# A hybrid decoder layer on eight cores: two elementwise products moved to GpSimd, with new orders on all engines

### What does this kernel compute?

```python
shift, scale, gate = jnp.split(jax.nn.silu(c) @ w_ada + b_ada, 3, axis=-1)
h = rms_norm(x, norm_g) * (1.0 + scale[:, None, :]) + shift[:, None, :]
xl, gl, q, k, v, ga = jnp.split(h @ w_in, cuts, axis=-1)

xl = causal_depthwise_conv(xl, conv_w, conv_b)
y_lru = rg_lru(xl, lru_wa, lru_ba, lru_wi, lru_bi, lru_lambda) * jax.nn.silu(gl)
# rg_lru: r, i = sigmoid(block-diagonal products of xl + bias)
#   log_a = -8 * r * softplus(-lam);  a = exp(log_a)
#   b = sqrt(1 - exp(2 * log_a)) * (i * xl)        (the root is 1 at the first step)
#   scan: h[t] = a[t] * h[t-1] + b[t]

# 8 heads of 64; q and k are RMS-normalised per head; blocks of 256 keys; each query
# sees its own block causally and the 3 past blocks with the largest q . mean(k)
y_att = moba_attention(q, k, v).reshape(B, S, D_ATTN) * jax.nn.silu(ga)

y = jnp.concatenate([y_lru, y_att], axis=-1) @ w_out
out = x + gate[:, None, :] * y
```

### What does the change do?

The gate product of a unit goes from VectorE to GpSimd (step "fy") and reads its operand from a new tile FO with two halves in place of the shared OT. In the recurrence, exp of twice the exponent (32 on ScalarE) becomes AA * AA (step "a2", 32 on GpSimd). The second sequence's gate row G1 loses its tile and lies in the second half of YL until it is stored. The five strings of orders are new; they also hold the new steps. The strings themselves are left out here, but for the beginning of GpSimd's.

```diff
 POOL_ORDER = (
-    "aaaaffbcbcbcbcbcbcedabcaddbcaaddbcabcbcdbcabcdbdacdbcabcddabcdbcbcbcdbacbcedbcbcddaadadbcdbcabdcbcbcdbbaccdbcdad"
+    "aaaafbcbcbcbcbcbcdadebcdagghhbcadagfdghbdachbcbcgbcdbchgdabcgghabcdagdgbhcdbcadhgbbccbcdgabbccbedcgbcgdhgdaghadg"
...
-    pool = [row("xl"), ss, row("rx", q_), [("tri", H, G0[H + 1] - 1) for H in range(64)], [("ones", 0, 0), ("ones", 0, 1)], [("wg", 0, 0), ("wo", 0, 0)]]
+    pool = [row("xl"), ss, row("rx", q_), [("tri", H, G0[H + 1] - 1) for H in range(64)], [("ones", 0, 0), ("ones", 0, 1)], [("wg", 0, 0), ("wo", 0, 0)],
+            [("fy", 0, H) for H in range(64)], row("a2")]
...
+    FO = sb("FO", [128, 2, 256], F32)
...
-    G1 = sb("G1", [128, 1024], F32)
...
+    G1 = YL[:, 1, :, :].rearrange("p a b -> p (a b)").bitcast(F32)
...
             elif k == "gx":
...
-                w.wait_ge(a_lru, ("aa", n, i))
-                e.activation(L["MM"], L["MM"], AF.Exp, bias=sm(S_HC2 + i), scale=sm(S_HC2 + i)) \
-                    .then_inc(a_lru.sem, a_lru.tick(("a2", n, i)))
             elif k == "sq":
-                w.wait_ge(a_lru, ("a2", n, i * 2 + 1))
+                w.wait_ge(g_a2, (n, i * 2))
+                w.wait_ge(g_a2, (n, i * 2 + 1))
...
             elif k == "zl":
...
+                if n == 1:
+                    w.wait_ge(st_g1, 0)
...
             elif k == "zg":
                 w.wait_ge(a_w, m)
                 if n:
-                    w.wait_ge(d_y, n * 8 - 1 if i >= 2 else n * 8 - 5)
+                    w.wait_ge(g_y, n * 8 - 1 if i >= 2 else n * 8 - 5)
...
             elif k == "fin":
...
-                w.wait_ge(d_y, H - 2)
+                w.wait_ge(d_ob, H - 2)
                 e.reciprocal(rd.rearrange("p (a d) -> p a d", d=1), ov[:, :, 64:65]).then_inc(d_y.sem, d_y.tick((H, 0)))
                 w.wait_ge(d_y, (H, 0))
-                w.wait_ge(*ot_read)
-                e.tensor_tensor(OT[:, 0:256].rearrange("p (a d) -> p a d", d=64), ov[:, :, 0:64], bcast(rd, [[1, 4], [0, 64]]),
+                w.wait_ge(g_y, H - 2)
+                e.tensor_tensor(FO[:, H % 2, :].rearrange("p (a d) -> p a d", d=64), ov[:, :, 0:64], bcast(rd, [[1, 4], [0, 64]]),
                                 ALU.mult).then_inc(d_ob.sem, d_ob.tick(H))
-                w.wait_ge(d_ob, H)
-                w.wait_ge(d_w, wn("zg", B // 2, (B % 2) * 2 + 1))
-                w.wait_ge(ld_y[hp], B - 1)
-                e.tensor_tensor(Y[:, hp, :, :], OT[:, 0:256].rearrange("p (q d) -> p q d", q=2),
-                                GA[:, (B % 2) * 2:(B % 2) * 2 + 2, hp * 128:(hp + 1) * 128], ALU.mult) \
-                    .then_inc(d_y.sem, d_y.tick(H))
-                ot_read = (d_y, H)
...
+            elif k == "a2":
+                L = LS[i % 2]
+                w.wait_ge(a_lru, ("aa", n, i))
+                e.tensor_tensor(L["MM"], L["AA"], L["AA"], ALU.mult).then_inc(g_a2.sem, g_a2.tick((n, i)))
+            elif k == "fy":
+                H, hp, B = i, i % 4, i // 4
+                w.wait_ge(d_ob, H)
+                w.wait_ge(d_w, wn("zg", B // 2, (B % 2) * 2 + 1))
+                w.wait_ge(ld_y[hp], B - 1)
+                e.tensor_tensor(Y[:, hp, :, :], FO[:, H % 2, :].rearrange("p (q d) -> p q d", q=2),
+                                GA[:, (B % 2) * 2:(B % 2) * 2 + 2, hp * 128:(hp + 1) * 128], ALU.mult) \
+                    .then_inc(g_y.sem, g_y.tick(H))
...
             elif k == "yd":
...
-                w.wait_ge(d_y, i)
+                w.wait_ge(g_y, i)
```

More of the change, by code:

```diff
@@ L80 @@
 PE_ORDER = (
[L81 to L90, removed]
@@ L91 @@
-ACT_ORDER = (
[L92 to L97, removed]
@@ L98 @@
-DVE_ORDER = (
[L99 to L105, removed]
+    "bbabbdcchchhicchihicidhcidoieohdefpifpjjolkepkelggchrgbgfibjoofroopdkbppbdloocchcjrhkophplicrhfifcdijdphkoopilgj"
@@ new lines @@
+    "qicpehpoogkppqlcigoohqqgpfiejoocpqqkoolpphfpeqeciodhoopjpcplkopohcoipqhcfdphioopcicdphpoohjicpdhoopiickoplophgpi"
+    "oopeipfpmoojeppooqpqnpkoogpoqlppqfoogepgoopjeooppfpopccphoochpdioopmkjplpoofdhpnoopqpkoolipcpicoophqppooqfpdphio"
+    "ocpcoophqhpooipjpoopckoohppiidpooipjpmoopglpoopqooppnqpkpoofgppooqlppoogppooqppooqeepooqppqpoofpoopgpojpoompkpoo"
+    "pjpoopepoolpepookpnpoopqoppfoopcpooplhopopgppooigooppggeppoofpoopcpoopjhopcpkoocppolqipjhpoofkloochppqihpoofpcqp"
+    "oophjpoopqpplooiicpidpoohdkjeicdhodkeepicqpoohfqpldcocphqqfijpiphoockdhdlcigpphoojickploophcieoopphqqiffdijppgoo"
@@ new lines @@
+    "qlqgpkeoogepqcppoohjeoppidooplcpoopqkchpooqhpopqicpchpoofhdpooiipcchpoojpicphfihpoocpkdplhoojieidiooppkmfflpqqnp"
+    "googooppgpqpooeoopgppjoopepooepqpcdfhoopmljpkcoopqoonhpcppiodpoolqhppkocpoohipqpcpooqpiioochpdhfppioocppoojcphko"
+    "ophilopgopjpoopiiepoopkmlopdppooqopnqoopfpepoopqppoojopfooppqpoomplkpoopopepoopgpoopqpoopqpojnopopoppolpoopkpoqp"
+    "oopqooppgepopopoopgpoopoppooppopoopqpoopoppoopoppoopqpoopoppooppopopoqppqqqqq")
+ACT_ORDER = (
+    "aaaaaacbbbbbbcbmcmdcdeeggmihjdhdfijfbkffeamamgemchmjcimbbabghjibkemebmcgchiafgjmmbdmmfhijbafmkfmeadmgbmhimeajdmd"
+    "bmcmgmbimhjbmkbemcmbmbacmgmbcmmbhimmfmmdjemmgdmmalhmjmfmkiammedffmgmmmdembabmbmcmmhgimmecjmmlhimmjbbmmkmmecmmbab"
+    "mmmmgmmbhjmmcmmgmmfimmmmlhmmejammfimmfmmkmdmdmmammemmfmgmmmmhmmgdmimdmmhmmjmlaemmbmmimmjfmmkfmmfafmmedmmbmmgmbhm"
+    "jbmimagmmeihjbmmkmmebmmgmmimmbacmchgjdbcachjddmmbkemibcbmmaegmmbhjccibfmgmbhimmjbdmmakeecgfamifmhdmfjdmbmgmdmacm"
+    "mibmmhjbmkmmbbammecmbmbmgmbaemmbhjcimgdmcmhjmeeiklfmmammffmmdmmfmmdgmdbcmemigmhbmmmlmbmcmijmhmbmjmbmmkbmmcmmebmg"
+    "mbhmmmifmgmmjdmhmmjcimmmlkmmmmdemmmgmmemmmmmhidmmjfmmmmmglmmmmmmmhijmmkmmmmfmmdfmmmmmmmmmmmmmmmmmmmmmmmm")
@@ new lines @@
+DVE_ORDER = (
+    "jjbbccbcbcaddddfgfgfhgfghfhgbbhfghfhglliishsmminllckinckfgjuoskdkjhdbpbqccmusddjopfsgfqfbmugghicfgunnhoopfqhsmjg"
+    "phqikstihfmbsglcnkijtjhfbgkcttokphbnlsqcmfttsgeeltolhfpqbgsmfgcnhftsgofpghnofhqfjjbggcshmfgphhfigsnkhqhlsrmlttbs"
+    "ickttopbjncoqklskeelpfmsgbfqijgfihrmgsithhcjfsfntgotnjphogqpfbfsggtiimhcjfgsqhhhrsktmtbsknjtknttcoollspittqbpqks"
+    "mcrsmlelesbtfcghknskkobkjnplioqfcgmpsjjqffthbgnmcnfgtghsoopjfqtpgmthhqhfbgscnlhfmgeelslbhftgscotsnjpfgfqstthhgbm"
+    "osjfgpqchfgkshmfgsnhiflsgntthjbcjophqomkibttckplqskeltfgsemhlsibnftcsfggthtnjjfgifosgibphhcffgqshfgmgbhopfiigqhm"
+    "slhhrcttsiknjonopbktckqlspieklesltijmqfigrftsgmfhjjtgsfhgnntfthhgfsogopqhpfqmgfsghnikimhhilsrtnitsoopjqlptsmtrsk"
+    "nltjqtmststopknlskopqqstststttttt")
@@ L106 @@
 POOL_ORDER = (
-    "aaaaffbcbcbcbcbcbcedabcaddbcaaddbcabcbcdbcabcdbdacdbcabcddabcdbcbcbcdbacbcedbcbcddaadadbcdbcabdcbcbcdbbaccdbcdad"
-    "dadddbcddabcbcdbbccadbcabcdbcdddabcdbadbccbcbdcdbcabcdadbcadbdcbcbcbdcbacdbcbcdbcadadddbcbcdbcdbbccdbcbcbcdddddd"
-    "dddd")
+    "aaaafbcbcbcbcbcbcdadebcdagghhbcadagfdghbdachbcbcgbcdbchgdabcgghabcdagdgbhcdbcadhgbbccbcdgabbccbedcgbcgdhgdaghadg"
+    "dbcgdbagcbcdhhgbcdbcabcbcdbcggddahhggddagddgghgabchdadbchbacghdbcgbcgbcdabcdgbchhdgdabgdbccdgbcdahbcggbdgcdhbcgg"
@@ L110 @@
+    "bacdagdbcdhggadhbcbdcbcgbacgdbcbacdbcgbchhgdagddggbcdbcgdbcghhbcdbcgbcdbbccdgghhdgdgddhggdhgdgdgdgdg")
 SP_ORDER = (
-    "faaaaaccceaebcfabcdabedecccbaccccacddabbeecadebccbadeacdebbcaccdabecccdbacecdecddcceaabbedcaccdbbaceccdcaecfcdeb"
-    "aceccbbabdaecdeadbeccccadbaeccbbdedeccccdeccddcceedccedceccdccedeccdedd")
+    "aaaacfaebfcccaeccacbdacdeebcbadebaacccccbdeaccddbbeeadacbccaedcdebccccedeadbabbcccdaecaeacdbecdcbebaccacfdedbbcc"
+    "cacedaeccbbdeadbccadeeccabcadebbcdcccdeecccccddedccceeccddeccecdeccdedd")
@@ L266, in build_program @@
         sig("d_" + k) for k in ("con", "par", "w", "vv", "hn", "ht", "km", "lru", "sel", "ob", "y", "ot"))
-    g_rstd, g_rsc, g_rs, g_tri, g_con = (sig("g_" + k) for k in ("rstd", "rsc", "rs", "tri", "con"))
+    g_rstd, g_rsc, g_rs, g_tri, g_con, g_y, g_a2 = (sig("g_" + k) for k in ("rstd", "rsc", "rs", "tri", "con", "y", "a2"))
     every = [ld_par, ld_con, ld_wbd, ld_dw, ld_adg, ld_wo, ld_gate, st_g1, p_w, p_qk, p_pv, a_par, a_w, a_sq, a_lru,
              a_ex, d_con, d_par, d_w, d_vv, d_hn, d_ht, d_km, d_lru, d_sel, d_ob, d_y, d_ot, g_rstd, g_rsc,
-             g_rs, g_tri, g_con] + ld_ada + ld_v + ld_wi + ld_x + ld_h + ld_y + st_out
+             g_rs, g_tri, g_con, g_y, g_a2] + ld_ada + ld_v + ld_wi + ld_x + ld_h + ld_y + st_out
     pe_plan, act_plan, dve_plan, pool_plan, sp_plan = orders()
@@ L624, in dve @@
             .then_inc(d_par.sem, d_par.tick("scb"))
-        e.tensor_scalar(sm(S_HC, S_HC + 4), sm(S_SP, S_SP + 4), -4.0, None, ALU.mult)
-        e.tensor_scalar(sm(S_HC2, S_HC2 + 4), sm(S_SP, S_SP + 4), -8.0, None, ALU.mult).then_inc(d_par.sem, d_par.tick("hc"))
+        e.tensor_scalar(sm(S_HC, S_HC + 4), sm(S_SP, S_SP + 4), -4.0, None, ALU.mult).then_inc(d_par.sem, d_par.tick("hc"))
         w.wait_ge(ld_con, 0)
```

### What does the profiler show before the change?

The page is one execution under the profiler, slowest core; times in us unless marked ns, Lnnn a source line. Parts: engine busy times, 40 slices in busy tenths (PEclk is TensorE's granted clock), DMA queues, the critical chain, the costliest instruction groups (busy, mean ns, idle before and its releaser), DMA issues.

```text
span 818.2 us, 20134 instructions; the slowest of 8 cores (815.3 to 818.2 us)
## 1 busy us (share of the span) xinstructions
PE 740.7 (91%) x6736; PEld 384.7 (47%) x6736; DVE 532.1 (65%) x1156; ACT 578.0 (71%) x765; POOL 272.4 (33%) x256
## 2 busy tenths in 40 slices
PE   0268899999999999999999999999999999999886
PEld 0223344444554555555554545444545555555442
DVE  1035688888777767766456888787778767655244
ACT  2103577778678788888998767667886788889870
POOL 7017224522741245211213645523641245111010
PEclk9999999999999999999999999999999999999999
DMA  8999984252154225332204326352253111122114
GB/s 167 181 198 163 169 135 114 46 152 49 32 162 111 80 58 111 101 80 74 85 2 107 99 78 141 83 151 83 56 137 66 63 38 52 39 82 63 55 56 136
DMA packets 68166, 78.80 MB, mean 96 GB/s; under 512 B 45921, under 2 KB 52193, under 8 KB 68066
## 3 DMA queue, kind: packets, MB, share of 16 engines
q1 hardware_dynamic: 58178, 62.05, 28.0%
q0 software_dynamic: 9888, 15.47, 12.7%
HBM read 65.70 MB, written 16.78 MB: 101 GB/s over the span
## 4 chain that ended last, share of the span: by engine, by line
PE 80%; DMA 5%; ACT 4%; issue 4%; DVE 4%; POOL 2%; DVEq 0%; ACTq 0%; POOLq 0%; SPq 0%
PE W L386 24%; PE W L517 13%; PE W L409 11%; PE OB L504 9%; PE S L477 8%; DMA KV<-w_ada 4%; PE S L483 4%; PE W L428 3%; ACT PT L607 2%; PE W L420 2%; PE W L433 2%; PE W L399 1%; POOL RSC L871 1%; PE W L439 1%; DVE HT L657 1%
## 5 line engine op out<-in xcount | busy, mean ns | idle before, releaser
L607 ACT ACTIVATE PT<-S 128x1024 bf16<-128x1024 f32 x224 | 222.7, 1023 | 31.6 <-PE S L483 20.0
L386 PE MATMUL W<-HT,WI 128*128 128x512 bf16 x1024 | 238.6, 379 | 2.3 <-DVE TMP L672 0.8
L883 POOL TENSOR_TENSOR PT<-PT,CB 128x512 bf16<-128x512 bf16 x64 | 77.9, 1217 | 311.5 <-ACT PT L603 304.2
L871 POOL TENSOR_TENSOR RSC<-SM 128x8 bf16<-128x8 f32 x64 | 113.6, 1776 | 118.8 <-DVE SM L677 118.8
L386 PEld LDWEIGHTS W<-HT,WI 128*128 128x128 bf16 x1024 | 93.9, 98 | 107.4 <-issue 9.2
L504 PEld LDWEIGHTS OB<-KV,PT 128*128 128x128 bf16 x2176 | 91.0, 97 | 60.8 <-issue 34.8
L504 PE MATMUL OB<-KV,PT 128*128 128x65 bf16 x2176 | 108.6, 194 | 8.7 <-ACT PT L607 4.4
L409 PE MATMUL W<-WI,HT 128*128 128x512 bf16 x480 | 113.4, 379 | 0.9 <-DVE SM L677 0.6
L477 PE MATMUL S<-QR,KV 64*128 64x256 bf16 (+1 forms) x1152 | 101.5, 266 | 3.5 <-ACT PT L607 3.2
L517 PE MATMUL W<-WO,YL 128*128 128x512 bf16 x256 | 66.6, 383 | 3.6 <-DMA YA<-Y 2.3
L409 PEld LDWEIGHTS W<-WI,HT 128*128 128x128 bf16 x480 | 43.7, 97 | 49.8 <-issue 4.5
(11 more groups left out here) (111 smaller groups left out, 974.1 us busy)
## 6 DMA issues: line engine op xcount, KB each, us to landing
X<-x SPq DMA_DIRECT2D x63, 512.0 KB, 4.3
out<-X SPq DMA_DIRECT2D x32, 512.0 KB, 3.0
WI<-w_in POOLq DMA_DIRECT2D x5, 1024.0 KB, 61.1
KV<-w_ada POOLq DMA_DIRECT2D x8, 512.0 KB, 25.8
KV<-w_ada POOLq DMA_DIRECT2D x2, 1024.0 KB, 59.3
WO<-w_out POOLq DMA_DIRECT2D x1, 2048.0 KB, 73.4
WI<-w_in POOLq DMA_DIRECT2D x8, 128.0 KB, 37.5
YA<-Y SPq DMA_TRANSPOSE x64, 3.1
```

Of the source, the lines that this page charges most:

```text
L386: o = e.matmul(wb(st)[:, :], WI[:, kt, ft * 128:(ft + 1) * 128], HT[:, n % 2, kt, :], start=(kt == 0), stop=(kt == 7))
L607: e.activation(PT[:, g % 2, :], S[g % 2][:, :], AF.Exp).then_inc(a_ex.sem, a_ex.tick(g))
L871: e.tensor_tensor(RSC[:, c:c + 8], sm(S_SSQS + c, S_SSQS + c + 8), bcast(sm(S_NHALF), [[0, 8]]), ALU.pow).then_inc(g_rsc.sem, g_rsc.tick(( ...
L883: e.tensor_tensor(p, p, bcast(TRI, [[0, 2], [0, 2], [1, 128]]), ALU.mult).then_inc(g_tri.sem, g_tri.tick(H))
```

### What were the times without the change?

| What | Value |
| --- | --- |
| median of 3 runs | 820.76 us (820.39 to 870.28) |
| profiled execution, time | 819.73 us |
| its span, slowest core (7) | 818.2 us |
| spans of the 8 cores | 815.3 to 818.2 us |
| TensorE (PE) busy | 740.7 us, 91% of the span |
| ScalarE (ACT) busy | 578.0 us, 71% |
| VectorE (DVE) busy | 532.1 us, 65% |
| GpSimd (POOL) busy | 272.4 us, 33% |
| share of the chain that ended last | PE 80%, DMA 5%, ACT 4%, DVE 4%, POOL 2%, issue 4% |

### Did it help?

The edit saved 0.54% of the run time.

The kernel after took 816.52 us (median of 4 runs, 816.12 to 816.85) against 821.03 us before on the same chip: a ratio of 0.9946 with a 95% interval of 0.9929 to 0.9963, so 4.5 us or 0.5% faster.

What follows compares the result with a forecast made beforehand. TensorE was taken to bound the kernel. Idle time won, some 2 us at the start, 3 in the middle and 1.5 in the tail, less 0.2 us at the end, gave 820.8 - 6 = 815 us, range 804 to 825.

Steps and rivals of the forecast that it cites:

- TensorE sets the end: Whole kernel: TensorE, busy 626.8 of 640 us between 100 and 740 us, sets the end; only its idle time can be won.
- little of the moved 56 us: Work moved off ScalarE and VectorE: little lies on the path; TensorE's waits are 4.4 us for exponentials, 2.1 us for triangle.
- the new start: From 40 to 100 us: the new order wins some 2 us of TensorE's 15.6 us idle time.
- the long middle: From 100 to 740 us: 3 us won of TensorE's 13.2 us idle time.
- the tail: From 740 to 800 us: 1.5 us won of TensorE's 6.8 us idle time.
- the slower last product: At the kernel's end: the last gate product is slower by some 0.2 us, estimated 0.7 us against 477 ns.
- a unit's end would gain: At a head's end: with OT no longer shared, it stops waiting for the output's add; no size of its own given.
- The sizes on GpSimd: GpSimd's 96 new products: estimated 1.2 us per square and 0.7 us per gate product, 83 us in all.
- The rival: GpSimd's in-order queue: waiting products hold back other work, 0.3 us at 64 heads, 19 us, giving 834 us; no separate chance.

Runs made afterwards that it cites:

- run 16: Not a run label: the words say that the kernel after, having waited 7.8 us for a weight, ran 16 matmuls in 6.48 us.

### Why was the prediction right, and for other reasons than it gave?

Forecast were 815 us and a small gain; measured were 816.5 us and a gain of 4.5 us. The sum came out, in part by luck: one of its terms brought nothing, and another is the rest of a loss and a gain that were not foreseen.

**The main cause.** The gain comes from the moves and the new orders together, and neither, as tried, has it alone. The new orders with both products on their old engines took 1.0019 of the time before (822.5 us); both products on GpSimd in the old orders took 1.0038 (823.2 us) at the better of two placements in GpSimd's queue; both together took 0.9946 (816.5 us). Added up, the two parts would give 1.0057. The 1.1% between that and the measured ratio, 9 us, comes of having both: orders laid out for the moved work, and the work moved. The gain shows as TensorE's idle time between 450 and 740 us: 8.4 us before, 7.9 us with the new orders alone, 9.0 us with the moves alone (both on core 7), 3.5 us after. Of the two moves, the gate product's is worth 4.6 us and the square's 3.2 us, each taken back by itself from the kernel after.

**That TensorE sets the end, and that only its idle time can be won:** right. Between 100 and 740 us it was busy 629.5 of 640 us after, and no matmul was taken away.

**That little of the moved 56 us (30.5 us of gate products on VectorE, 26.0 us of exponentials on ScalarE) lies on the path:** wrong for the new orders, right for the old. The prediction read this from TensorE's waits for ScalarE's exponentials and GpSimd's triangle in the trace of the kernel before; it listed none for VectorE, though there were some 4.8 us of them from 100 to 740 us. In that kernel's orders it holds: moving the 64 gate products alone changed nothing (1.0000). In the new orders the same move is worth 4.6 us and the square's move 3.2 us. With both products on their old engines the new orders have TensorE wait 5.2 us for VectorE between 450 and 740 us, where it waited some 2.5 us before and 1.8 us in the kernel after; with the gate product alone put back it is 4.9 us. The waits of one order did not tell what work is on the path of another.

**That the new start would bring 2 us:** about right up to 100 us, and lost again right behind it. From 40 to 100 us idle time fell by 2.0 us, as forecast. By TensorE's work, each matmul counted by its columns, the kernel was 1.1 us ahead at 100 us on core 7, though it had waited 7.8 us for a weight that was still on its way and then run 16 matmuls in 6.48 us, at a granted clock of 0.50 to 0.61, where the first 16 of that line took 3.62 us before; it made that good by 100 us. From 100 to 120 us it then lost 3.6 us: TensorE stood idle for 3.0 us, against 0.9 us before, and behind two of these waits the clock fell to 0.63, so that 8 matmuls took 3.29 us in place of 1.89. The prediction has no term for this.

**That the long middle would bring 3 us:** near as a net, but not as what it is made of. Idle time from 100 to 740 us fell by 2.7 us. By TensorE's work this is the loss of 3.6 us from 100 to 120 us, and 6 us made up between 450 and 740 us; in between nothing changed.

**That the tail would bring 1.5 us, less 0.2 us for the slower last product:** the tail brought nothing, and this is the term that was most off. The kernel was 3.5 us ahead at 740 us and 3.6 us at its end. The 0.2 us hold, nearly: from the end of the last division to the start of the transposing DMA it took 0.66 us before and 0.92 us after.

**That a unit's end would gain because its division no longer shares OT with the output:** nothing of its own was seen. TensorE's wait for that division was 2.1 us before, 2.2 us with the own tile FO and the gate product moved in the old orders, and 0.4 us in the kernel after; VectorE's own idle time in front of the division was 9.1 us before and 10.8 us after.

**The sizes on GpSimd:** right. 740 ns for a gate product (0.7 us forecast), 1130 ns for a square (1.2 us), 83 us in all, as forecast; GpSimd's busy time rose by 80 us. The Trainium skill ("GPSIMD Engine Reference", 3.1) gives 4497 ns for a `tensor_tensor` add of 2048 float32 columns, which scales to an estimate of 1124 ns at 512; the trace agrees, with 1130 ns in the mean (median 1040 ns).

**The rival, that GpSimd's in-order queue holds back triangles, key scales and squares:** it did not happen in the kernel after (TensorE waited 0.8 us for triangles, 2.1 us before), but it is real. With the moves in the old orders and no care for the queue, TensorE's waits for key scales rose from 2.6 to 4.7 us and the kernel took 1.0058 of the time before; with care, ScalarE waited 13.0 us for squares and it took 1.0038. The 834 us that the prediction gave for this case lie some 8 us above even the slower of the two.

**What stays open:** which of the five new strings uses the freed time, and how the loss in the old orders divides between ScalarE's wait for squares and the rest. No run changed one engine's string alone. Nor was the new middle run with the old start, or the cause of the waits from 100 to 120 us followed up; the new orders with both products on their old engines have part of that loss too (0.9 to 1.5 us on the six cores). And both halves were tried as they are: orders laid out afresh for the products on their old engines, or a third placement in GpSimd's old string, might do better than 1.0019 and 1.0038.

### What carries over to other kernels?

In a kernel whose engines each follow a fixed order, work taken off an engine with room can be worth nothing, or less, until the other orders are laid out again for it: here 0.0% and +0.4% without that, -0.5% with it. Judge such a change with its orders and its moves apart and together, and don't read from the waits of the old order what the new one can gain. At the start count work done rather than busy time, since a wait can be paid a second time in clock: from 40 to 120 us TensorE was busy for 63.45 us before and 63.35 us after, and yet it had done 2.5 us less work after. And follow such a count past the first large wait: here what a wait of 7.8 us had cost was made good within 40 us, and what several short ones cost later was not.

### What did the runs show of the hardware?

The second price of a wait was larger than I had thought: in a wait of 7.8 us TensorE's granted clock fell to the lower of its two levels (1.2 GHz, 0.50 from 52 to 56 us), and 16 matmuls of 512 columns took 6.48 us in place of 3.62. Two short waits of 0.84 and 1.07 us close together were also followed by a window at 0.63.

GpSimd's product of 256 columns took 740 ns and that of 512 columns 1130 ns, so half the size costs two thirds of the time, though the types differ too (the gate and its product are bf16, all else float32); against VectorE the gate product was 1.55 times as long (740 against 477 ns). The Trainium skill ("Perfetto Trace Analysis", Optimizing Scalar/DVE Operations) warns that moving operations between VectorE and GpSimd "might not help", because they share a read port. These runs show both outcomes for the same move, 0.0% in one order and 0.56% in the other, so here the order decided; what the port costs no run here separates.
